# One weight split and its neighbours moved in the SwiGLU stages of a two-layer decoder trunk

## The chip, the cores and the metric

The kernel runs on one core of one Trainium2 chip. The metric is device time in microseconds for one execution. The program is one launch for the whole trunk.

## The reference, cut to what matters

```python
def swiglu_ffn(x, w_in, w_out):
    gate, up = jnp.split(x @ w_in, 2, axis=-1)
    return (jax.nn.silu(gate) * up) @ w_out

for i in range(DEPTH):                                    # DEPTH = 2
    x = x + 0.5 * swiglu_ffn(rms_norm(x, ffn1_norm[i]), ffn1_w_in[i], ffn1_w_out[i])
    xn = rms_norm(x, mix_norm[i])
    x = x + (pool_conv_mixer(xn, ...) if i % 2 == 0 else sgu_mixer(xn, ...))
    x = x + 0.5 * swiglu_ffn(rms_norm(x, ffn2_norm[i]), ffn2_w_in[i], ffn2_w_out[i])
return rms_norm(x, final_norm)
```

There are 256 tokens, the model width is 1024, and the inner width of a feed-forward part is 2816, so `w_in` is 1024 by 5632 and `w_out` 2816 by 1024. All data are float32. `pool_conv_mixer` takes, among other things, a mean over trailing windows of 2, 4, 8 and 16 tokens; near the start of the sequence the divisor is the smaller number of tokens that exist. The "pooling shares" are the reciprocals of these divisors.

## The kernel before, in words

There are six stages in a row, `k` = 0 to 5: ffn, pooling and convolution mixer, ffn, ffn, gating mixer, ffn. The four ffn stages, 0, 2, 3 and 5, run the same code.

**Slabs and splits.** Weights come from HBM in slabs of 128 by 2048 float32 (1 MB). To keep float32 accuracy, every operand of a product is split into a high and a low part, and each product is made of three (lines 1692 to 1694). ScalarE makes the high part of a slab, `w_hi` (`split`, line 737), then VectorE the low part, `w_lo` (`split`, line 1150), and TensorE waits for the second. Slab number `i` of the stage that starts at slab `b` is written `b + i`. Most slabs land in three raw buffers; six places of w_hi and w_lo are used in turn.

**Units.** An ffn stage has eleven units of 256 inner columns each, gate and up side by side in one row of 512 columns. Units 0 to 3, 6, 7 and 10 are plain (`unit` on TensorE): two slabs, and for each half `t` of the 128 tokens a row in bank `ga` (t = 0) or `ub` (t = 1). The other four come as two pairs (`seven`): their 2 by 2 blocks of products are made with seven products of block sums instead of eight. The pairs start at slab 6 (units 4 and 5 in the code's count) and slab 21 (units 8 and 9). The slabs of a pair lie in four "quads" (three in `scratch`, one in `gain`), and their sums and differences are formed there by VectorE (`weight_sum`, line 1408).

**Behind a row.** ScalarE takes the silu of the gate half (`gate_rows`, line 853 or 856), VectorE multiplies with the up half (`half`, through `product_rows`, line 1331 in stage 0 and 1335 elsewhere), which also frees the bank. VectorE transposes the result in blocks of 32 (`to_blocks`, line 1342). Four small DMAs on SyncE's queue then move the blocks to their turned places (`to_turn`, line 390, tile `xs`). From the turned block ScalarE makes the high part of the hidden activations (`hidden_hi`, line 864) and VectorE the low part (`hidden_lo`, line 1349). With these TensorE later multiplies the slabs of `w_out` into the banks `acc`.

**Order.** There is no scheduler. Each engine runs a list written out by hand, and semaphores join the lists. An engine that waits in one instruction does not get to the next one of its list. In this place the lists meet: TensorE makes the last product of the first pair (slab 18), unit 6 (slabs 19 and 20), the second pair's first product B11 (slab 21), then unit 7 (slabs 22 and 23). Unit 7 writes the bank `ga` that unit 6 has filled, so TensorE waits:

```python
pe.wait_ge(ga_free, f)          # f + 7: half(6, 0) is done
rows_in(n, 0, 0, ...)           # 12 products with slab b+22
pe.wait_ge(ub_free, f)          # half(6, 1) is done
rows_in(n, 1, 0).then_inc(slab_used, 1)
slab_ready(n + 1)               # low part of slab b+23
```

Slab b+21 is quad 0 and is loaded on SyncE's queue by `load_quad(0, w_in, 0, 8)`, ahead of `to_turn(d + 5)` (unit 4's blocks) and `to_turn(d + 6)` (unit 5's blocks).

Of the kernel before, what the change touches and what calls it, by code (L numbers as in the profile page):

```python
# [27 lines left out]
def hybrid_trunk(nc, x, ffn1_norm, ffn1_w_in, ffn1_w_out, mix_norm, ffn2_norm, ffn2_w_in, ffn2_w_out,  # L28
# [22 lines left out]
    SEVEN = (6, 21)  # L51
# [32 lines left out]
    for k, (kind, *_) in enumerate(stages):  # L84
        for i in range(slabs_of[kind]):
            n = base[k] + i
# [27 lines left out]
    with ExitStack() as ctx:  # L114
# [110 lines left out]
        def by_quarters(tile, slot):  # L225

            return tile[:, 2 * slot:2 * slot + 2, :].rearrange("p c (t a j) -> p (c t) a j", t=TT, a=4)
# [8 lines left out]
        def slab(n):  # L236

            if n in quad_of:
                return quads[QUAD_OF[quad_of[n][1]]]
            return raw[:, raw_of[n] % RAW, :]  # L240
# [474 lines left out]
        def _(act):  # L715
# [6 lines left out]
            def split(n):  # L722


                if n not in quad_of:
                    act.wait_ge(raw_landed[raw_of[n] % RAW], 32 * (raw_of[n] // RAW + 1))
                else:
                    p, what = quad_of[n]
                    if what in SUM_OF:
                        act.wait_ge(sum_ready, 3 * p + SUM_OF[what])  # L730
                    elif what == T3:
                        act.wait_ge(added_up, 16 * (p + 1))
                    else:
                        act.wait_ge(quad_landed[QUAD_OF[what]], 32 * (p + 1))
                if free_after[n]:
                    act.wait_ge(slab_used, free_after[n])
                act.activation(w_hi[:, slot_of[n], :], slab(n), ACT.Copy).then_inc(hi_split, 1)  # L737
# [120 lines left out]
            def hidden_hi(k, v):  # L858


                if v >= 4:
                    act.wait_ge(slab_used, base[k] + OUT_AT[v - 4] + 1)
                act.wait_ge(turn_landed, 64 * (ffn0[k] + v + 1))
                act.activation(by_quarters(act_hi, v % 4), turn, ACT.Copy).then_inc(h_hi_done, 1)  # L864

            def side_hi_of(k, j, t):

                if j == 0:
                    act.wait_ge(slab_used, sums_free[k])
                act.wait_ge(side_sum, 4 * (ffn0[k] // STEPS) + j + 1)  # L870
                act.activation(sums_hi[:, j, :, :], side[t].rearrange("p (a t) -> p a t", a=4), ACT.Copy,
                               scale=1.0 if j else -1.0).then_inc(side_hi, 1)
# [6 lines left out]
            def keep_first(k, z):  # L879

                if z == SEVEN[0]:
                    act.wait_ge(side_ready, 4 * (ffn0[k] // STEPS) + 4)
                act.wait_ge(slab_used, base[k] + z + B11 + 1)
                act.activation(side[0], bank_x[:, :], ACT.Copy).then_inc(kept, 1)
# [28 lines left out]
            def seven(k, z, v):  # L913

                n, p, f = base[k] + z, len(SEVEN) * (ffn0[k] // STEPS) + SEVEN.index(z), fill0[k]
                split(n + 7)
                if z == SEVEN[0]:
                    side_hi_of(k, 2, 0)
                    side_hi_of(k, 3, 1)
                keep_first(k, z)  # L920
                keep_in_gates(k, z, v, 1, T1, row[0])
                hidden_hi(k, v - 1)
                split(n + 8)
                split(n + 9)
                split(n + 10)
                split(n + 11)
                keep_in_gates(k, z, v, 0, T2, bank_x)
                split(n + 12)
                split(n + 13)
                gate_joined(0, p, k == 0)  # L930
                gate_joined(1, p, k == 0)
                gate_other(0, None, f + v + 1, side[0], k == 0)
                split(n + 14)
                hidden_hi(k, v)
                gate_other(1, n + T4 + 1, f + v + 1, bank_x, k == 0)

            for k, (kind, *_) in enumerate(stages):
                b, f = base[k], fill0[k]
# [8 lines left out]
                if kind == "ffn":  # L947
# [7 lines left out]
                    def gate_of(t, j, v, n):  # L955
                        gate_rows(t, b + n, r + j, f + v, ACT.Silu, scaled=late)
# [23 lines left out]
                    split(b + 12)  # L980
                    hidden_hi(k, 2)
                    seven(k, SEVEN[0], 4)
                    split(b + 21)
                    split(b + 22)
                    hidden_hi(k, 5)
                    gate_of(0, 4, 6, 19)
                    negate(p + 1)
                    gate_of(1, 4, 6, 19)
                    split(b + 23)
                    split(b + 24)  # L990
                    split(b + 25)
                    gate_of(0, 5, 7, 22)
# [15 lines left out]
                elif kind == "mix0":  # L1008
# [4 lines left out]
                    n = small[("hidden", k)]  # L1013
# [127 lines left out]
        def _(dve):  # L1141
# [5 lines left out]
            def split(n):  # L1147

                dve.wait_ge(hi_split, n + 1)
                dve.tensor_tensor(w_lo[:, slot_of[n], :], slab(n), w_hi[:, slot_of[n], :].bitcast(F32),  # L1150
                                  ALU.subtract).then_inc(lo_split, 1)
# [194 lines left out]
            def hidden_lo(k, v):  # L1346

                dve.wait_ge(h_hi_done, ffn0[k] + v + 1)
                dve.tensor_tensor(by_quarters(act_lo, v % 4), turn, by_quarters(act_hi, v % 4).bitcast(F32),  # L1349
                                  ALU.subtract).then_inc(h_done, 1)  # L1350
# [65 lines left out]
            def seven(k, z, v):  # L1416

                n, p, f, g = base[k] + z, len(SEVEN) * (ffn0[k] // STEPS) + SEVEN.index(z), fill0[k], gated0[k]
                late = k == 0
                if z == SEVEN[0]:  # L1420
                    side_sums(False)
                weight_sum(p, T2)
                split(n + 7)
                if z == SEVEN[0]:
                    side_lo(k, 2, 0)
                    side_lo(k, 3, 1)
                dve.wait_ge(kept, 3 * p + 1)
                join(p, n + B21 + 1, side[0], bank_z)
                hidden_lo(k, v - 1)
                split(n + 8)  # L1430
                split(n + 9)
                split(n + 10)
                weight_sum(p, T4)
                split(n + 11)
                dve.wait_ge(kept, 3 * p + 3)
                join(p, n + B22 + 1, sgh[:, :, 0, :], row[0].rearrange("p (a n) -> p a n", a=2))
                split(n + 12)
                join(p, n + T3 + 1, sgh[:, :, 1, :], bank_x.rearrange("p (a n) -> p a n", a=2))
                split(n + 13)
                for t in range(TT):  # L1440
                    dve.wait_ge(joined, 3 * p + 2 + t)
                    product_rows(t, g + 2 * v, late, sgh[:, 1, t, :])
                    to_blocks(t, f + v)
                dve.wait_ge(blocks_ready, TT * (ffn0[k] + v + 1))
                product_rows(0, g + 2 * v + 2, late, side[0][:, WIDTH:WIDE])
                split(n + 14)
                hidden_lo(k, v)
                product_rows(1, g + 2 * v + 2, late, bank_x[:, WIDTH:WIDE])
                to_blocks(0, f + v + 1)
                to_blocks(1, f + v + 1)  # L1450

            def shares():

                dve.wait_ge(consts, CONSTS)
                for g, w in enumerate(POOL_WINDOWS):
                    dve.tensor_scalar(share[:, g, :], cnt_i[:, :], float(w), None, ALU.min)\
                        .then_inc(share_done, 1)
                dve.wait_ge(share_done, G)
                dve.reciprocal(share[:, :, :], share[:, :, :]).then_inc(share_done, 1)
                dve.wait_ge(share_done, G + 1)  # L1460
                dve.tensor_copy(window[:, :, 0, 0:16], share[:, :, :]).then_inc(share_done, 1)

            for k, (kind, *_) in enumerate(stages):
                b, f, e = base[k], fill0[k], ffn0[k]
# [10 lines left out]
                if kind == "ffn":  # L1475
# [7 lines left out]
                    def half(v, t):  # L1483

                        dve.wait_ge(blocks_ready, TT * (e + v))
                        product_rows(t, g + 2 * v, late)
# [28 lines left out]
                    split(b + 12)  # L1515
                    blocks_of(3)
                    seven(k, SEVEN[0], 4)
                    split(b + 21)
                    split(b + 22)
                    weight_sum(p + 1, T1)  # L1520
                    half(6, 0)
                    half(6, 1)
                    split(b + 23)
                    blocks_of(6)
                    split(b + 24)
                    split(b + 25)
# [13 lines left out]
                    split(b + 38)  # L1540
                    nxt = b + 39
                    split_to(b + 39)
                    if k == 0:
                        shares()
                    hidden_lo(k, 10)
                    split_to(b + 40)
                elif kind == "mix0":
# [3 lines left out]
                    n = small["taps"]  # L1551
# [4 lines left out]
                    n = small["columns"]  # L1556
# [58 lines left out]
                    n = small["var"]  # L1615
# [5 lines left out]
                    n = small["spread"]  # L1621
# [15 lines left out]
                else:  # L1637
# [26 lines left out]
                    for half in range(2):  # L1664
                        for j in (2 * half, 2 * half + 1):
                            n = small[("spatial", j)]
# [450 lines left out]
```

## Time and profile before

| | |
|---|---|
| median of 3 runs | 887.66 us (886.03 to 887.9) |
| the profiled execution's own time | 887.28 us |
| its span, from the first to the last instruction | 885.5 us |
| TensorE (PE) busy | 98% of the span |
| VectorE (DVE) busy | 81% |
| ScalarE (ACT) busy | 56% |
| GpSimd (POOL) busy | 10% |
| all DMA, mean over the span | 215 GB/s |
| granted TensorE clock, mean | 0.997 |

Busy shares are averages over all stages. The time of the run is 1.8 us above the span; what the chip does before the first and after the last instruction lies there.

### The profile page before, as it was taken

To read this page: it belongs to the slowest core of one execution; us is meant where nothing else is said; L and a number is where in the kernel's file an instruction comes from. 1 tells how busy PE (TensorE), PEld (TensorE's weight loads), DVE (VectorE), ACT (ScalarE), POOL (GpSimd) and SP (SyncE) were. 2 spreads that over 40 slices of the span, in tenths; PEclk is the share of its full clock that TensorE was granted. 3 is DMA by queue.
4 is the path that set the end of the run, shared out by engine and by line. 5 is a ranking of instruction groups with operands and counts; after the bars stand their busy time and mean duration, and the time that the engine had idled before them with its cause. 6 is when DMAs were issued, how large, how long until landed. Compare 5 with 4: busy or idle time off the path is not lost.

```text
span 885.5 us, 10587 instructions
## 1 busy us (share of the span) xinstructions
PE 864.3 (98%) x4006; PEld 715.7 (81%) x4006; DVE 713.7 (81%) x726; ACT 499.7 (56%) x543; POOL 85.7 (10%) x78
## 2 busy tenths in 40 slices
PE   9999999989999999999999999999999999999997
PEld 8787878869778888788888887887899888887886
DVE  5988888768977989698769896987697668888884
ACT  7565475447864646564556465654654446546543
POOL 1000000038930000000020000000300000000000
PEclk9999999999999999999999999999999999999999
DMA  8974875664337964965868649657895658478551
GB/s 285 315 246 152 276 241 195 223 211 148 135 108 235 309 180 146 328 200 176 265 207 284 182 152 314 203 176 252 260 317 173 215 161 255 154 246 265 172 173 60
DMA packets 153979, 190.32 MB, mean 215 GB/s; under 512 B 8333, under 2 KB 137385, under 8 KB 152904
## 3 DMA queue, kind: packets, MB, share of 16 engines
q1 hardware_dynamic: 152184, 180.72, 62.4%
q0 software_dynamic: 1152, 8.39, 4.6%
q8 instruction: 32, 0.52, 0.2%
q10 hardware_dynamic: 592, 0.53, 0.2%
q14 instruction: 19, 0.16, 0.1%
HBM read 168.11 MB, written 1.05 MB: 191 GB/s over the span
## 4 chain that ended last, share of the span: by engine, by line
PE 53%; DVE 24%; DMA 6%; issue 5%; ACT 5%; POOL 3%; SPq 3%; POOLq 0%; ACTq 0%; DVEq 0%
DVE w_lo L1150 13%; PE acc L1692 6%; PE acc L1694 6%; PE acc L1693 6%; PE ga L1692 5%; PE ga L1694 5%; PE ga L1693 5%; DMA xs<-xs 5%; PE ub L1694 4%; PE ub L1692 4%; PE ub L1693 4%; ACT w_hi L737 3%; DVE xs L1342 2%; SPq L390 2%; DVE xs L1364 2%
## 5 line engine op out<-in xcount | busy, mean ns | idle before, releaser
L1150 DVE TENSOR_TENSOR w_lo<-raw,w_hi 128x2048 fp32r<-128x2048 f32 x111 | 253.7, 2292 | 29.6 <-ACT w_hi L737 29.3
L737 ACT ACTIVATE w_hi<-raw 128x2048 fp32r<-128x2048 f32 x119 | 226.5, 1909 | 15.5 <-DMA raw<-in_ffn_w_out_dram 8.1
L1692 PE MATMUL acc<-w_hi,act_hi 128*128 128x512 f32 x416 | 164.5, 395 | 5.2 <-DVE act_lo L1349 3.6
L1694 PE MATMUL acc<-w_hi,act_lo 128*128 128x512 f32 x416 | 162.5, 391 | 0.0
L1693 PE MATMUL acc<-w_lo,act_hi 128*128 128x512 f32 x416 | 162.3, 390 | 0.0
L1150 DVE TENSOR_TENSOR w_lo<-scratch,w_hi 128x2048 fp32r<-128x2048 f32 x48 | 109.0, 2285 | 8.8 <-ACT w_hi L737 8.7
L1692 PE MATMUL ga<-w_hi,xn_hi 128*128 128x512 f32 x256 | 101.8, 398 | 6.4 <-DVE sgh L1335 3.9
L1692 PE MATMUL ub<-w_hi,xn_hi 128*128 128x512 f32 x256 | 99.8, 390 | 0.3 <-DVE scratch L1321 0.3
L1694 PE MATMUL ga<-w_hi,xn_lo 128*128 128x512 f32 x256 | 99.8, 390 | 0.0
L1693 PE MATMUL ga<-w_lo,xn_hi 128*128 128x512 f32 x256 | 99.7, 390 | 0.0
L1694 PE MATMUL ub<-w_hi,xn_lo 128*128 128x512 f32 x256 | 99.7, 389 | 0.0
L1693 PE MATMUL ub<-w_lo,xn_hi 128*128 128x512 f32 x256 | 99.7, 389 | 0.0
L1692 PEld LDWEIGHTS acc<-w_hi,act_hi 128*128 128x128 f32 x416 | 78.4, 189 | 24.3 <-issue 6.3
L737 ACT ACTIVATE w_hi<-scratch 128x2048 fp32r<-128x2048 f32 x48 | 90.8, 1909 | 10.9 <-DVE scratch L1408 10.9
L1694 PEld LDWEIGHTS acc<-w_hi,act_lo 128*128 128x128 f32 x416 | 78.5, 189 | 16.5
L1693 PEld LDWEIGHTS acc<-w_lo,act_hi 128*128 128x128 f32 x416 | 78.6, 189 | 15.6
L864 ACT ACTIVATE act_hi<-xs 128x512 fp32r<-128x512 f32 x44 | 27.7, 629 | 86.2 <-DMA xs<-xs 86.2
L1692 PEld LDWEIGHTS ga<-w_hi,xn_hi 128*128 128x128 f32 x256 | 48.1, 188 | 19.8 <-issue 7.6
L1349 DVE TENSOR_TENSOR act_lo<-xs,act_hi 128x512 fp32r<-128x512 f32 x44 | 30.4, 690 | 35.6 <-ACT act_hi L864 35.6
L1692 PEld LDWEIGHTS ub<-w_hi,xn_hi 128*128 128x128 f32 x256 | 48.1, 188 | 11.0 <-DVE scratch L1321 0.7
L1694 PEld LDWEIGHTS ga<-w_hi,xn_lo 128*128 128x128 f32 x256 | 48.0, 188 | 10.2
L1694 PEld LDWEIGHTS ub<-w_hi,xn_lo 128*128 128x128 f32 x256 | 48.0, 188 | 10.0
(224 smaller groups left out, 1319.7 us busy)
## 6 DMA issues: line engine op xcount, KB each, us to landing
raw<-in_ffn_w_in_dram SPq DMA_DIRECT2D x108, 512.0 KB, 5.8
raw<-in_ffn_w_out_dram SPq DMA_DIRECT2D x88, 512.0 KB, 4.8
scratch<-in_ffn_w_in_dram SPq DMA_DIRECT2D x48, 512.0 KB, 6.9
xs<-xs SPq DMA_DIRECT2D x176, 64.0 KB, 2.6
gain<-in_ffn_w_in_dram SPq DMA_DIRECT2D x16, 512.0 KB, 5.7
scratch<-gain POOLq DMA_DIRECT2D x8, 1024.0 KB, 10.1
raw<-in_sgu_w_in_dram SPq DMA_DIRECT2D x16, 512.0 KB, 5.0
raw<-in_ab_w_in_dram SPq DMA_DIRECT2D x12, 512.0 KB, 5.3
```

What stands on the lines that cost most here:

```text
L390: sp.dma_start(turn_rows[:, a, :], block_rows[Q * a:Q * (a + 1)]).then_inc(turn_landed, 16)
L737: act.activation(w_hi[:, slot_of[n], :], slab(n), ACT.Copy).then_inc(hi_split, 1)
L864: act.activation(by_quarters(act_hi, v % 4), turn, ACT.Copy).then_inc(h_hi_done, 1)
L1150: dve.tensor_tensor(w_lo[:, slot_of[n], :], slab(n), w_hi[:, slot_of[n], :].bitcast(F32), ALU.subtract).then_inc(lo_split, 1)
L1342: dve.transpose(blocks[:, :, :, t, :].rearrange("p b c j -> p c b j"), sgh[:, 1, t, :].rearrange("p (c i b) -> p c b i", c=2, b=4))\
L1349: dve.tensor_tensor(by_quarters(act_lo, v % 4), turn, by_quarters(act_hi, v % 4).bitcast(F32), ALU.subtract).then_inc(h_done, 1)
L1364: dve.tensor_tensor(side[t].rearrange("p (a t) -> p a t", a=4), left, right, op).then_inc(side_step, 1)
L1692: pe.matmul(dst, s_hi, m_hi, start=start, stop=False, skip_group_check=onto)
L1693: pe.matmul(dst, s_hi, m_lo, start=False, stop=False, skip_group_check=onto)
L1694: return pe.matmul(dst, s_lo, m_hi, start=False, stop=stop, skip_group_check=onto)
```

## The change

Three things move; no operation is added or taken away.

1. In the first pair's code (`seven` with `z == SEVEN[0]`) both engines split slab b+21, the first slab of the second pair, right behind slab b+20. Before, that split stood after `seven`: on ScalarE behind `hidden_hi` of unit 4 and unit 5's second gate, on VectorE behind `hidden_lo` of unit 4, unit 5's second product and its two block transposes.
2. Slab b+23, the second of unit 7, is split earlier: on ScalarE ahead of `hidden_hi` of unit 5 and unit 6's gates, on VectorE between the two half products of unit 6 instead of behind both.
3. In stage 0 the pooling shares (six small VectorE instructions) are made in the second pair's code behind the split of slab b+35, and no longer near the stage's end, ahead of `hidden_lo` of unit 10.

```diff
@@ ScalarE, seven
                 gate_other(0, None, f + v + 1, side[0], k == 0)
                 split(n + 14)
+                if z == SEVEN[0]:
+                    split(n + 15)
                 hidden_hi(k, v)
                 gate_other(1, n + T4 + 1, f + v + 1, bank_x, k == 0)
@@ ScalarE, the stage
                     seven(k, SEVEN[0], 4)
-                    split(b + 21)
                     split(b + 22)
+                    split(b + 23)
                     hidden_hi(k, 5)
                     gate_of(0, 4, 6, 19)
                     negate(p + 1)
                     gate_of(1, 4, 6, 19)
-                    split(b + 23)
                     split(b + 24)
@@ VectorE, seven
                 product_rows(0, g + 2 * v + 2, late, side[0][:, WIDTH:WIDE])
                 split(n + 14)
+                if z == SEVEN[0]:
+                    split(n + 15)
+                elif k == 0:
+                    shares()
                 hidden_lo(k, v)
@@ VectorE, the stage
                     seven(k, SEVEN[0], 4)
-                    split(b + 21)
                     split(b + 22)
                     weight_sum(p + 1, T1)
                     half(6, 0)
+                    split(b + 23)
                     half(6, 1)
-                    split(b + 23)
                     blocks_of(6)
@@ VectorE, near the stage's end
                     split_to(b + 39)
-                    if k == 0:
-                        shares()
                     hidden_lo(k, 10)
```

The order of instructions on ScalarE in stage 2, from the end of the first pair: `w_hi<-scratch` at the first such place is slab b+21, the `w_hi<-raw` around it are b+22 and b+23, `act_hi` is `hidden_hi` (first unit 4, then unit 5), `sgh<-ga` and `sgh<-ub` are unit 6's gates, `scratch<-scratch` is the negation of a weight sum. Before:

```order
L864 ACTIVATE act_hi<-xs 128x512
L911 ACTIVATE sgh<-tp 128x256
L737 ACTIVATE w_hi<-scratch 128x2048
L737 ACTIVATE w_hi<-raw 128x2048
L864 ACTIVATE act_hi<-xs 128x512
L856 ACTIVATE sgh<-ga 128x256
L877 ACTIVATE scratch<-scratch 128x2048
L856 ACTIVATE sgh<-ub 128x256
L737 ACTIVATE w_hi<-raw 128x2048
```

With the change:

```order
L737 ACTIVATE w_hi<-scratch 128x2048
L864 ACTIVATE act_hi<-xs 128x512
L911 ACTIVATE sgh<-tp 128x256
L737 ACTIVATE w_hi<-raw 128x2048 x2
L864 ACTIVATE act_hi<-xs 128x512
L856 ACTIVATE sgh<-ga 128x256
L877 ACTIVATE scratch<-scratch 128x2048
L856 ACTIVATE sgh<-ub 128x256
```

One split now stands ahead of each of the two `act_hi` copies that wait for turned blocks.

The same place on VectorE in stage 2 (`act_lo` is `hidden_lo`, first unit 4, then unit 5; `sgh<-ga` is `half(6, 0)`, `sgh<-ub` is `half(6, 1)`; `scratch<-scratch` is `weight_sum`). Before:

```order
L1349 TENSOR_TENSOR act_lo<-xs,act_hi 128x512
L1335 TENSOR_TENSOR sgh<-tp,sgh 128x256
L1342 STREAM_TRANSPOSE xs<-sgh 128x2x4x32 x2
L1150 TENSOR_TENSOR w_lo<-scratch,w_hi 128x2048
L1150 TENSOR_TENSOR w_lo<-raw,w_hi 128x2048
L1408 TENSOR_TENSOR scratch<-scratch 128x2048
L1335 TENSOR_TENSOR sgh<-ga,sgh 128x256
L1335 TENSOR_TENSOR sgh<-ub,sgh 128x256
L1150 TENSOR_TENSOR w_lo<-raw,w_hi 128x2048
L1349 TENSOR_TENSOR act_lo<-xs,act_hi 128x512
```

With the change:

```order
L1151 TENSOR_TENSOR w_lo<-scratch,w_hi 128x2048
L1350 TENSOR_TENSOR act_lo<-xs,act_hi 128x512
L1336 TENSOR_TENSOR sgh<-tp,sgh 128x256
L1343 STREAM_TRANSPOSE xs<-sgh 128x2x4x32 x2
L1151 TENSOR_TENSOR w_lo<-raw,w_hi 128x2048
L1409 TENSOR_TENSOR scratch<-scratch 128x2048
L1336 TENSOR_TENSOR sgh<-ga,sgh 128x256
L1151 TENSOR_TENSOR w_lo<-raw,w_hi 128x2048
L1336 TENSOR_TENSOR sgh<-ub,sgh 128x256
L1350 TENSOR_TENSOR act_lo<-xs,act_hi 128x512
```

`half(6, 0)` has one slab split fewer ahead of it, counted from unit 4's `hidden_lo`, and the split of b+23 has changed places with `half(6, 1)`.

VectorE near the end of stage 0, with the shares in the last rows but two; the last row is `hidden_lo` of unit 10. Before:

```order
L1331 SCALAR_TENSOR_TENSOR sgh<-ub,rstd,sgh 128x256
L1342 STREAM_TRANSPOSE xs<-sgh 128x2x4x32
L1150 TENSOR_TENSOR w_lo<-raw,w_hi 128x2048 x2
L1456 TENSOR_SCALAR share<-cnt_i 128x16 x4
L1459 RECIPROCAL share<-share 128x64
L1461 COPY scratch<-share 128x4x16
L1349 TENSOR_TENSOR act_lo<-xs,act_hi 128x512
```

With the change they stand in the second pair's code, behind slab b+35 and ahead of `hidden_lo` of unit 8:

```order
L1151 TENSOR_TENSOR w_lo<-raw,w_hi 128x2048
L1461 TENSOR_SCALAR share<-cnt_i 128x16 x4
L1464 RECIPROCAL share<-share 128x64
L1466 COPY scratch<-share 128x4x16
L1350 TENSOR_TENSOR act_lo<-xs,act_hi 128x512
```

The six small instructions have moved up by one half of a pair, one plain unit and the last loads of the stage.

## Rows read from the trace of the kernel before

**Rows 1.** The page, part 1: busy time, share, instructions.

```profile
PE 864.3 (98%) x4006; PEld 715.7 (81%) x4006; DVE 713.7 (81%) x726; ACT 499.7 (56%) x543; POOL 85.7 (10%) x78
```

**Rows 2.** Waits of PE, whole span: total us, times, longest us.

```profile
PE ga L1692 <- DVE sgh L1335: 3.9, 3, 1.5
PE acc L1692 <- DVE act_lo L1349: 3.6, 2, 2.4
...
PE ga L1692 <- DVE w_lo L1150: 0.8, 4, 0.2
```

**Rows 3.** Timeline of PE: start, length, instruction, [idle before, releaser].

```profile
111.52 0.47 PE L1692 MATMUL ga<-w_hi,xn_hi 128*128 128x512 f32 x1 [1.06 <-DVE sgh L1331]
...
182.68 0.47 PE L1692 MATMUL acc<-w_hi,act_hi 128*128 128x512 f32 x1 [2.42 <-DVE act_lo L1349]
...
370.76 0.47 PE L1692 MATMUL ga<-w_hi,xn_hi 128*128 128x512 f32 x1 [1.08 <-DVE sgh L1335]
...
373.61 0.39 PE L1692 MATMUL ub<-w_hi,xn_hi 128*128 128x512 f32 x1
...
802.51 0.47 PE L1692 MATMUL ga<-w_hi,xn_hi 128*128 128x512 f32 x1 [1.49 <-DVE sgh L1335]
```

**Rows 4.** Timeline of DVE in stage 2, 360 to 375 us.

```profile
361.50 0.69 DVE L1349 TENSOR_TENSOR act_lo<-xs,act_hi 128x512 fp32r<-128x512 f32 x1 [3.43 <-ACT act_hi L864]
...
363.58 2.29 DVE L1150 TENSOR_TENSOR w_lo<-scratch,w_hi 128x2048 fp32r<-128x2048 f32 x1
...
368.00 2.28 DVE L1408 TENSOR_TENSOR scratch<-scratch 128x2048 f32<-128x2048 f32 x1
370.20 0.42 DVE L1335 TENSOR_TENSOR sgh<-ga,sgh 128x256 f32<-128x256 f32 x1
...
374.33 2.29 DVE L1150 TENSOR_TENSOR w_lo<-raw,w_hi 128x2048 fp32r<-128x2048 f32 x1 [1.31 <-ACT w_hi L737]
```

**Rows 5.** Timeline of ACT in stage 2, the same stretch.

```profile
360.84 0.63 ACT L864 ACTIVATE act_hi<-xs 128x512 fp32r<-128x512 f32 x1 [5.09 <-DMA xs<-xs]
...
367.81 0.64 ACT L864 ACTIVATE act_hi<-xs 128x512 fp32r<-128x512 f32 x1 [2.46 <-DMA xs<-xs]
368.35 0.36 ACT L856 ACTIVATE sgh<-ga 128x256 f32<-128x256 f32 x1
370.31 1.91 ACT L877 ACTIVATE scratch<-scratch 128x2048 f32<-128x2048 f32 x1 [1.60 <-DVE scratch L1408]
```

**Rows 6.** DMA issued between 350.77 and 350.90 us: size, us to landing.

```profile
scratch<-in_ffn_w_in_dram SPq DMA_DIRECT2D x1, 512.0 KB, 6.2
```

**Rows 7.** DMA issued between 358.37 and 358.50 us, the same view.

```profile
raw<-in_ffn_w_in_dram SPq DMA_DIRECT2D x1, 512.0 KB, 5.4
```

**Rows 8.** Timelines of ACT in stage 0 (first row) and stage 5.

```profile
110.33 0.46 ACT L853 ACTIVATE sgh<-ga,rstd 128x256 f32<-128x256 f32 x1
...
792.59 0.63 ACT L864 ACTIVATE act_hi<-xs 128x512 fp32r<-128x512 f32 x1 [5.50 <-DMA xs<-xs]
...
800.14 0.37 ACT L856 ACTIVATE sgh<-ga 128x256 f32<-128x256 f32 x1
```

**Rows 9.** Second pair, stage 0: timelines of POOL, DVE, ACT.

```profile
154.84 0.20 POOL L596 MEMSET scratch<- 128x120 f32 x1
...
165.37 0.69 DVE L1349 TENSOR_TENSOR act_lo<-xs,act_hi 128x512 fp32r<-128x512 f32 x1 [4.15 <-ACT act_hi L864]
...
180.56 0.63 ACT L864 ACTIVATE act_hi<-xs 128x512 fp32r<-128x512 f32 x1 [2.08 <-DMA xs<-xs]
...
180.72 0.40 DVE L1456 TENSOR_SCALAR share<-cnt_i 128x16 f32<-128x16 int32 x4
...
181.85 0.68 DVE L1349 TENSOR_TENSOR act_lo<-xs,act_hi 128x512 fp32r<-128x512 f32 x1
```

**Rows 10.** Stretch around the place in stage 2: busy us by engine, clock, DMA.

```profile
355.90:376.70 20.80, 19.53 (x86) 15.53 (x84) 14.07 (x12) 11.80 (x11) 0.87 (x1) 1.00 0.99 327
```

**Rows 11.** DMA issued between 782.12 and 782.30 us, stage 5.

```profile
scratch<-in_ffn_w_in_dram SPq DMA_DIRECT2D x1, 512.0 KB, 6.8
```

## The prediction

> **What bounds the kernel now.** The page's busy shares come first [rows 1]: PE is busy for 98% of the span, VectorE (DVE) for 81%, ScalarE (ACT) for 56%. Moving work on DVE or ACT can pay only where PE stands still, so the next view is PE's waits [rows 2]. Three of its lines touch the change. PE waits 3.9 us, in three waits, for half products of the unscaled form (stages 2, 3 and 5); stage 0 has the same wait with the scaled product, 1.06 us [rows 3]. It waits four times for a low part ahead of bank `ga`, 0.8 us in all: one per ffn stage, the wait for slab b+23. And it waits 2.42 us at the end of stage 0 for `hidden_lo` of unit 10 [rows 3].
>
> Then stage 2 in detail. PE restarts at 370.76 after 1.08 idle, so it was free at 369.68; its releaser is `half(6, 0)` [rows 3]. The timeline of DVE shows why [rows 4]: DVE stands idle for 3.43 us until 361.50, and from there works without a gap through `hidden_lo` of unit 4, a product, two transposes, the splits of b+21 (363.58) and b+22 and the weight sum (368.00), and reaches `half(6, 0)` only at 370.20. Its gate was done at 368.35 + 0.36 = 368.71 [rows 5]. So `half(6, 0)` stood about 1.5 us behind DVE's own list, with 3.43 us of idle time just ahead of that list.
>
> **Part 1, the split of b+21.** It costs 2.2 us of DVE from start to start (2.29 with its tail) and 1.91 of ACT, like every 2048-wide copy there. Nothing is saved; it moves into idle time, if its data are there. The second half of quad 0 is issued at 350.8 and lands 6.2 us later [rows 6], at 357.0. ACT is idle from 355.75 to 360.84, 5.09 us, waiting for the turned block [rows 5], so its copy can run from 357.1 to 359.0, and DVE's from 359.1 to 361.3. `hidden_lo` of unit 4 starts at 361.50 as before: it fits with 0.2 us to spare. DVE then goes from the transposes straight to b+22 at 363.6, to the weight sum at 365.8, and is free at 368.0.
>
> Now ACT is what is late. Its gate of unit 6 ends at 368.71, because the gate stands behind `hidden_hi` of unit 5, which waits until 367.81 for its turned block [rows 5]. Those four DMAs start when unit 5's transposes are done, and these don't move. So `half(6, 0)` starts at 368.8 and ends at 369.2, and with the 0.14 us that PE takes to restart before (370.20 + 0.42 to 370.76) PE could go at 369.4. It is free at 369.7: the wait of 1.08 goes.
>
> The Trainium skill (TensorE: Matmul & The Clock Gate, "Architectural detail: the array is 16× 32×32, not 1× 128×128") says that ScalarE's and VectorE's queues are strict FIFO, which speaks against a full gain: unit 6's gate cannot pass the waiting copy. If it could, stage 0's 1.06 and what is left in stages 3 and 5 would go too, 1.4 us more. The trace agrees with the rule: in rows 5 the gate starts only 0.54 us after the copy that had waited 2.46.
>
> **Part 2, the split of b+23.** On ACT it now stands ahead of that waiting `hidden_hi`. The slab's second half is issued at 358.4 and lands 5.4 us later [rows 7], at 363.8; the copy ends at 365.8, inside the 2.46 us for which ACT waits until 367.81 [rows 5], so it delays nothing. (The place it writes is that of slab 18, and that of b+21 is slab 16's; PE is done with both before unit 6.) On DVE it runs from 369.2 to 371.4 and then `half(6, 1)` until 371.8. PE needs `half(6, 1)` for bank `ub`, 2.85 us after it starts `ga` (370.76 and 373.61) [rows 3], at about 372.5. What was late, b+23's low part at 374.33 + 2.29 = 376.6 [rows 4], is ready five us earlier: the four waits of 0.2 go, 0.8 us in all [rows 2]. If that cover were gone, the cost would be at most the 2.2 us of one split per stage.
>
> **The other three stages.** In stage 0 unit 6's gate itself ends late, at 110.33 + 0.46 = 110.79 [rows 8], because the turned block lands later there. `half(6, 0)` (0.48 scaled) ends at 111.4, and PE restarts at 111.5 as before [rows 3]: no gain. In stage 5 the gate ends at 800.51 [rows 8], `half(6, 0)` at 801.04, PE at 801.18; it is free at 802.51 - 1.49 = 801.02 [rows 3]. So 0.16 stays and 1.33 goes. Stage 3 repeats stage 5: 3.9 less 1.08 and 1.49 leaves 1.3 us, of which I let 0.15 stay. Together 1.08 + 1.33 + 1.2 = 3.6 us.
>
> **Part 3, the shares.** Near the end of stage 0 DVE makes them from 180.72 to 181.94, and `hidden_lo` of unit 10 follows at 181.85 though its copy on ACT started at 180.56 [rows 9]. In stage 2 `hidden_lo` starts 0.66 us after that copy does (360.84 and 361.50) [rows 4, 5], which would be 181.22 here. So 0.63 us of the 2.42 go; the rest is the landing of the block itself. At the new place DVE is idle for 4.15 us ahead of 165.37 [rows 9], which hides the 1.2 us. The shares also wait for GpSimd's fills of the windows, done at 155.04 [rows 9]; without the idle time they would put `hidden_lo` of unit 8 off by 1.2 us at most.
>
> **Sum.** 3.6 + 0.8 + 0.6 = 5.0 us, and 887.28 - 5.0 = 882.3. The profiled execution is 0.4 us below the median of the runs shown, so 882.5 is what I give. What PE gains is kept if later work moves with it: loads, splits and turned blocks behind this place are all started by PE's or DVE's own steps, and DVE reaches unit 7's part nearly 5 us earlier than before.
>
> **Rivals.** *A, the turned block takes the place of the wait.* DMA is busy at a share of 0.99 in this stretch [rows 10], so its landings can move. In stage 0 the gate ends 0.33 us after PE is free (110.79 and 111.52 - 1.06), in stage 2 0.97 before (368.71 and 369.68) [rows 3, 5, 8]. If unit 5's block comes by this difference, 1.3 us, later in stages 2, 3 and 5, `half(6, 0)` is where it was, and only parts 2 and 3 pay: 887.3 - 1.4 = 885.9. For it: stage 0. Against it: the loads issued ahead of the block are the same as before.
>
> *B, the end of a stage takes some back.* At two stage ends, 0 and 3, PE waits for unit 10's `hidden_lo`, 3.6 us [rows 2]. If landings there stay at their times while PE comes earlier, the gains of these stages (0.8 and 1.4) are waited away: 884.5. Against it: that block's DMAs start from PE's own last rows.
>
> *C, stage 0 gains too.* If its block lands as in the other stages, 1.06 more goes: 881.2.
>
> *D, slower: the early split holds up the turned block.* Quad 0's landing now decides when ACT may take up `hidden_hi` of unit 4, unit 5's gate and with them DVE's transposes, the next block and unit 6's gate. Room is 0.2 us in stage 2. In stage 5 quad 0 is issued at 782.1 and lands 6.8 later [rows 11], at 788.9; ACT is done at 790.9 and DVE at 793.2, and `hidden_lo` is due at 792.59 + 0.66 = 793.25 [rows 8]: no room at all. Each us that quad 0 lands later, in all four stages, costs 4 us, after 0.8 for the rooms and PE's 0.3 in stage 2: the change is 4L - 0.8 - 5.0. It turns at L = 1.45 us; at 2 us the time is 889.5. Against it: quad 0 is issued ahead of everything that moves, and block and quad share one queue, so they tend to be late together.
>
> *E, nothing changes*, because the reordered lists meet another wait at the same place: 887.3. Against it: in rows 4 and 5 both engines have the idle time that is to be filled.
>
> **How the numbers follow.** My forecast, 4 to 6 us less, has a chance of 0.62; A 0.12, B 0.10, C 0.08, D 0.05, E 0.03. The range reaches from C with a little scatter, 880.8, to A, 885.9; half of A, D and E lie outside, some 0.15. A measurement of this kernel can tell about 0.2%, 1.8 us, from no change, which puts the border at 885.9. Faster: forecast, B, C and half of A, 0.86; the same: the rest of A and E, 0.09; slower: D, 0.05.
>
> **What would show it.** In the trace after: DVE's split of b+21 sits in the idle time ahead of `hidden_lo` of unit 4, and that idle time falls from 3.4 us to 1.5 or less in two pieces; PE's wait for `half(6, 0)` is gone or under 0.3 us in stages 2, 3 and 5 and stays near 1.1 in stage 0; the four waits of 0.2 are gone; the wait of 2.42 falls to about 1.8. The prediction is wrong if `hidden_lo` of unit 4 comes later after unit 4's block than 0.7 us (D), if PE's waits at `ga` stay because ACT's gate ends later (A), or if the waits at the stage ends grow (B).

## The result, and the profile after

| | before | changed |
|---|---|---|
| median | 886.16 us (10 runs, 883.82 to 887.9) | 880.23 us (10 runs, 877.67 to 883.7) |
| ratio to before | 1 | 0.9936 (0.9918 to 0.9954) |
| profiled execution | 887.28 us, span 885.5 | 882.08 us, span 880.3 |
| mean granted clock | 0.997 | 0.995 |

The ratio makes 5.7 us (4.1 to 7.3) less. The forecast gain of 5.0 us lies inside that interval. The time forecast, 882.5, is 2.3 us too high, and the median lies 0.6 us below the range.

The page's busy shares are as before [rows 1], since no operation was added or taken away:

```profile
PE 863.2 (98%) x4006; PEld 717.2 (81%) x4006; DVE 714.6 (81%) x726; ACT 500.6 (57%) x543; POOL 86.1 (10%) x78
```

PE's waits, in the columns of [rows 2]. Of its three lines, that for the unscaled half product and that for `w_lo` at `ga` are gone. The one for unit 10's low part has grown:

```profile
PE acc L1694 <- DVE act_lo L1350: 5.1, 2, 3.1
PE ga L1694 <- DVE sgh L1332: 1.9, 2, 1.2
```

PE's timeline at the places of [rows 3]. In stage 0 the wait ahead of unit 7 stays (1.25). In stage 2 no wait is listed. The ends of stages 0 and 3 show 3.09 and 1.97, where 2.42 and 1.22 [rows 2, 3] had been:

```profile
109.96 0.47 PE L1694 MATMUL ga<-w_hi,xn_hi 128*128 128x512 f32 x1 [1.25 <-DVE sgh L1332]
...
181.33 0.47 PE L1694 MATMUL acc<-w_hi,act_hi 128*128 128x512 f32 x1 [3.09 <-DVE act_lo L1350]
...
367.82 0.39 PE L1696 MATMUL tp<-w_hi,xn_lo 128*128 128x512 f32 x1
368.29 0.47 PE L1694 MATMUL ga<-w_hi,xn_hi 128*128 128x512 f32 x1
...
615.55 0.47 PE L1694 MATMUL acc<-w_hi,act_hi 128*128 128x512 f32 x1 [1.97 <-DVE act_lo L1350]
```

DVE in stage 2, which answers to [rows 4]. The split of b+21 (357.76) stands in what had been idle time, and 1.14 + 0.25 us of that are left. `half(6, 0)` (367.72) follows the weight sum and now waits 0.84 us, for ACT:

```profile
357.76 2.29 DVE L1151 TENSOR_TENSOR w_lo<-scratch,w_hi 128x2048 fp32r<-128x2048 f32 x1 [1.14 <-ACT w_hi L737]
360.31 0.69 DVE L1350 TENSOR_TENSOR act_lo<-xs,act_hi 128x512 fp32r<-128x512 f32 x1 [0.25 <-ACT act_hi L864]
...
364.60 2.28 DVE L1409 TENSOR_TENSOR scratch<-scratch 128x2048 f32<-128x2048 f32 x1
367.72 0.42 DVE L1336 TENSOR_TENSOR sgh<-ga,sgh 128x256 f32<-128x256 f32 x1 [0.84 <-ACT sgh L856]
368.06 2.28 DVE L1151 TENSOR_TENSOR w_lo<-raw,w_hi 128x2048 fp32r<-128x2048 f32 x1
370.26 0.42 DVE L1336 TENSOR_TENSOR sgh<-ub,sgh 128x256 f32<-128x256 f32 x1
```

ACT in the same stretch, which answers to [rows 5]. The copy of b+21 starts at 355.81, that of b+23 at 362.88. Unit 6's gate (367.26) stands right behind the copy that waited 1.92 us for its turned block, and decides when `half(6, 0)` starts:

```profile
355.81 1.92 ACT L737 ACTIVATE w_hi<-scratch 128x2048 fp32r<-128x2048 f32 x1 [1.51 <-DMA scratch<-in_ffn_w_in_dram]
359.64 0.63 ACT L864 ACTIVATE act_hi<-xs 128x512 fp32r<-128x512 f32 x1 [1.92 <-DMA xs<-xs]
...
362.88 1.92 ACT L737 ACTIVATE w_hi<-raw 128x2048 fp32r<-128x2048 f32 x1 [0.52 <-DMA raw<-in_ffn_w_in_dram]
366.72 0.63 ACT L864 ACTIVATE act_hi<-xs 128x512 fp32r<-128x512 f32 x1 [1.92 <-DMA xs<-xs]
367.26 0.37 ACT L856 ACTIVATE sgh<-ga 128x256 f32<-128x256 f32 x1
```

At the end of stage 0 [rows 9] the shares are out of the way: they run at 159.10, in DVE's idle time, and `hidden_lo` of unit 10 starts 0.66 us after its copy on ACT does. But that copy itself waits 3.91 us for the turned block:

```profile
159.10 0.40 DVE L1461 TENSOR_SCALAR share<-cnt_i 128x16 f32<-128x16 int32 x4
...
179.83 0.63 ACT L864 ACTIVATE act_hi<-xs 128x512 fp32r<-128x512 f32 x1 [3.91 <-DMA xs<-xs]
...
180.49 0.69 DVE L1350 TENSOR_TENSOR act_lo<-xs,act_hi 128x512 fp32r<-128x512 f32 x1 [2.25 <-ACT act_hi L864]
```

Where the time came from is best read from PE's own positions. Both programs have the same 4006 products in one order, so each can be set beside its twin. The table gives by how much the changed kernel is ahead (start of a product before, less start of the same product after). The last column compares a second profile of each kernel (886.16 and 877.03 us, below).

```
PE's lead of the changed kernel, us        first profiles    second profiles
stage 0, unit 7's first row (ga)           1.75 to 1.56      -0.14 to 0.41
stage 0, unit 7's next bank ga (b+23)      1.53 to 2.01       0.38 to 0.92
stage 0, the end's wait                    2.02 to 1.35       0.94 to 1.70
   and the 5 us behind it                  1.35 to 1.36       1.70 to 3.28
stage 2, unit 7's first row                1.47 to 2.47       3.12 to 4.76
stage 2, b+23                              2.51 to 2.97       4.78 to 5.24
stage 2, the end                           3.00 to 3.36       5.28 to 6.32
stage 3, unit 7's first row                3.35 to 4.66       6.18 to 7.42
stage 3, b+23                              4.66 to 5.13       7.45 to 7.92
stage 3, the end's wait                    5.15 to 4.39       7.94 to 7.39
   and the 2.5 us behind it                4.39 to 2.79       7.39 to 7.39
stage 5, unit 7's first row                2.96 to 4.68       7.43 to 8.64
stage 5, b+23                              4.70 to 5.17       8.62 to 9.13
last product                               5.20               9.14
```

The seven places that the forecast names as gains in parts 1 and 2 (three first rows, four times b+23) add up to 5.9 us in the first pair of profiles and 6.1 in the second. What makes 5.2 or 9.1 of it lies elsewhere, above all at the ends of the stages. In the first pair the changed kernel loses 0.7 and 0.8 us in the waits at the ends of stages 0 and 3 and 1.6 behind the second of them; 1.2 us that it had gained by 80 us (a wait of 0.96 that the first profile before shows and its second does not) make up for part of that. In the second pair it is the kernel before that loses, 0.8 us in the first end's wait, 1.6 behind it and 1.0 at the end of stage 2.

### The profile page after: what moved, and what is told of

Same layout as the page of the kernel before. It is cut to its first block, busy times and chain, and to the rows that moved or that the text cites. A ratio compares the mean times of both kernels' runs of the same rounds, so it can differ in the third digit from the quotient of the medians.

```text
span 880.3 us, 10587 instructions
## 1 busy us (share of the span) xinstructions
PE 863.2 (98%) x4006; PEld 717.2 (81%) x4006; DVE 714.6 (81%) x726; ACT 500.6 (57%) x543; POOL 86.1 (10%) x78
## 4 chain that ended last, share of the span: by engine, by line
PE 69%; DVE 16%; ACT 4%; issue 3%; DMA 3%; POOL 3%; SPq 2%; POOLq 0%; ACTq 0%; DVEq 0%
DVE w_lo L1151 8%; PE acc L1694 7%; PE acc L1696 7%; PE acc L1695 7%; PE ga L1694 7%; PE ga L1696 7%; PE ga L1695 7%; PE ub L1696 6%; PE ub L1694 6%; PE ub L1695 6%; PE tp L1696 2%; PE tp L1694 2%; PE tp L1695 2%; DMA xs<-xs 2%; ACT w_hi L737 2%
## 5 line engine op out<-in xcount | busy, mean ns | idle before, releaser
L1695 PEld LDWEIGHTS ub<-w_lo,xn_hi 128*128 128x128 f32 x256 | 48.1, 188 | 9.8
```

The lines of the kernel that those rows point to most:

```text
L1695: pe.matmul(dst, s_hi, m_lo, start=False, stop=False, skip_group_check=onto)
```

## The experiments

All kernels compute the whole reference. Ratios are to the kernel before, run on the same chip in the same rounds.

**1. Part 1 alone.** Against the kernel before, the same edit in ACT's and DVE's code:

```diff
@@ seven
                 split(n + 14)
+                if z == SEVEN[0]:
+                    split(n + 15)
@@ the stage
                 seven(k, SEVEN[0], 4)
-                split(b + 21)
                 split(b + 22)
```

> Part 1 alone: slab b+21 is split ahead of the turned block, everything else as before. Theory 1 (VectorE's list made PE wait at unit 7's first row): PE's waits there go in stages 2, 3 and 5 (1.08, 1.37 and 1.49 us before) and stay near 1.1 in stage 0; 3.6 to 4.5 us less than the kernel before, ratio about 0.995 to 0.996. Rival (the two splits share the gain about equally, the wait only moves to the low part of slab b+23): the 0.2 us waits at b+23 grow to 1 us or more and the gain is under 2 us.

Measured: 880.94 us (6 runs) beside 886.13; ratio 0.9949 (0.993 to 0.9967), 4.5 us less. PE's waits at unit 7 are at most 0.1 in stages 2, 3 and 5, as expected, and 0.69 in stage 0, where about 1.1 was expected. The waits for `w_lo` at `ga` are gone too, though b+23 stands where it stood. These are its PE waits, and DVE's split of b+23 in stage 2. It waits 1.31 us for ACT's copy and ends at 372.54, just before PE starts on that slab at 372.59:

```profile
PE acc L1694 <- DVE act_lo L1350: 2.3, 2, 1.8
PE ga L1694 <- DVE sgh L1332: 1.4, 2, 0.7
```

```profile
370.25 2.29 DVE L1151 TENSOR_TENSOR w_lo<-raw,w_hi 128x2048 fp32r<-128x2048 f32 x1 [1.31 <-ACT w_hi L737]
```

What follows: part 1 brings most of the gain, and takes part 2's four waits with it, because DVE comes to b+23 one split earlier, if only just in time in stage 2.

**2. Part 2 alone.** Against the kernel before:

```diff
@@ ScalarE
                 split(b + 22)
+                split(b + 23)
                 hidden_hi(k, 5)
...
                 gate_of(1, 4, 6, 19)
-                split(b + 23)
@@ VectorE
                 half(6, 0)
+                split(b + 23)
                 half(6, 1)
-                split(b + 23)
```

> Part 2 alone: slab b+23 is split between the two half products, slab b+21 stays behind the turned block. Theory 1: PE's four waits of 1.06 to 1.49 us at unit 7's first row stay, the four waits of 0.2 us for b+23 go; by those gaps 0.8 us less, by the positions of PE's products after such a wait (0.36 to 0.57 us each, found by laying the two traces side by side) 2.0 us less. If only 0.8 shows in the positions too, the extra is not the restart after a wait but something else in that execution.

Measured: 884.56 us (12 runs) beside 886.13; ratio 0.9982 (0.9964 to 0.9999), 1.6 us less (0.1 to 3.2). The waits for the half product stay at 1.11, 1.43, 1.25 and 1.14, in the four stages. No line for `w_lo` at `ga` is left:

```profile
PE ga L1692 <- DVE sgh L1335: 3.8, 3, 1.4
PE ga L1692 <- DVE sgh L1331: 1.8, 2, 1.1
```

What follows: by itself part 2 pays, by PE's positions beside the kernel before, 0.47 or 0.48 us at each of its four places. That is 1.9 in all, as expected, and more than twice the 0.8 us that the listed waits come to. The time alone could not tell the two apart. Part 2 adds nothing that can be measured to part 1 (0.9949 and 0.9936, overlapping intervals).

**3. Part 3 alone.** Against the kernel before, ACT unchanged, and on DVE:

```diff
@@ seven
                 split(n + 14)
+                if z == SEVEN[1] and k == 0:
+                    shares()
                 hidden_lo(k, v)
@@ the stage
                 split_to(b + 39)
-                if k == 0:
-                    shares()
                 hidden_lo(k, 10)
```

> Part 3 alone: the shares at their new place. Theory 1: at the end of stage 0 the low part of unit 10 starts 0.66 us after its copy on ScalarE instead of 1.29, so 0.6 us of the stage's end go; the time moves by less than a measurement of this kernel can tell (ratio 0.998 to 1.001). Rival (the shares cost as much at the new place): the low part of unit 8 comes later than 0.7 us after its copy.

Measured: 885.35 us (12 runs) beside 886.13; ratio 0.9998 (0.9985 to 1.0011). The low part of unit 10 starts 0.66 us after its copy, as expected, and that of unit 8 0.67, so the rival is out. The 0.63 us were not seen in the time; they lie inside the interval, and stay open. The wait at the end of stage 0 was 1.84 here.

**4. Unit 6's gate ahead of the waiting copy.** Against the changed kernel, ACT alone:

```diff
                 split(b + 23)
-                hidden_hi(k, 5)
                 gate_of(0, 4, 6, 19)
+                hidden_hi(k, 5)
                 negate(p + 1)
```

> The changed kernel, and on ScalarE unit 6's first gate ahead of the copy of unit 5's turned block. Theory 1 (in stage 0 the gate stands behind a copy that waits for its DMA): the wait of 1.25 us at unit 7's first row in stage 0 goes as well, about 1.2 to 1.5 us less than the changed kernel, ratio to the kernel before about 0.992. Rival (VectorE's list is still what is late there): the wait stays above 1 us and the time is that of the changed kernel.

Measured: 877.9 us (6 runs) beside 886.13; ratio 0.9911 (0.989 to 0.9931). That is 2.2 us below the changed kernel by the two ratios, where 1.2 to 1.5 were expected; their intervals overlap a little. In stage 0 PE's wait of 1.25 ahead of unit 7 is gone. By PE's positions beside the first profile after, unit 7 gives 1.8 us: 1.1 in stage 0 (where a wait of 0.14 for bank `ub` comes up instead), and 0.3 each in stages 2 and 3, where the last 0.08 and 0.06 went. The rest arises elsewhere. ACT in the changed kernel (first fence) and here (second):

```profile
108.23 0.63 ACT L864 ACTIVATE act_hi<-xs 128x512 fp32r<-128x512 f32 x1 [3.27 <-DMA xs<-xs]
108.77 0.46 ACT L853 ACTIVATE sgh<-ga,rstd 128x256 f32<-128x256 f32 x1
```

```profile
106.09 0.46 ACT L853 ACTIVATE sgh<-ga,rstd 128x256 f32<-128x256 f32 x1
109.47 0.63 ACT L864 ACTIVATE act_hi<-xs 128x512 fp32r<-128x512 f32 x1 [2.93 <-DMA xs<-xs]
```

The gate, whose data had been there, ran 2.7 us earlier, and the copy still waited for its block. So what kept stage 0's wait was the gate's place in ACT's list, as the prediction's working has it. This agrees with the rule cited there from the Trainium skill (TensorE: Matmul & The Clock Gate, "Architectural detail: the array is 16× 32×32, not 1× 128×128"): ScalarE's queue is strict FIFO. This version has the lowest median of all.

**5. Quad 0 late on purpose.** Against the changed kernel, on SP's queue:

```diff
                     sp.wait_ge(lo_split, b + z + T4 + 1)
-                    load_quad(0, w_in, 0, 8)
                     load_quad(2, w_in, 0, 9)
+                    load_quad(0, w_in, 0, 8)
                     to_turn(d + 5)
```

> The changed kernel with the two quads of the second pair loaded in the other order: the first slab (quad 0) is loaded behind quad 2, so that it lands about 2.8 us later. Theory 1 with rival D of the prediction (the early split holds up the turned block when its data are late): ScalarE's split of b+21 ends about 3 us later, the low part of unit 4 comes more than 2 us after its copy could have started, and PE's waits at unit 7's first row come back, 2.4 to 3.9 us in each of the four stages; 10 us or more above the changed kernel, 6 us or more above the kernel before, and more where the clock drops behind such waits. Rival (the landing of quad 0 does not matter, since the split only fills idle time): the time of the changed kernel within 2 us.

Measured: 890.78 us (10 runs) beside 885.87; ratio 1.0057 (1.0036 to 1.0078), 5.0 us slower than before. PE's waits at unit 7 are 2.50, 2.25, 1.68 and 2.29, three of them shorter than the 2.4 to 3.9 expected, and the loss against the kernel before is less than the 6 us expected. Rival D's chain is to be seen in stage 2, against the rows of ACT and DVE after. PE itself runs 0.8 us later than there. The copy of b+21 starts 3.41 us later (359.22 for 355.81), `hidden_hi` of unit 4 stands behind it without a wait, the next block's copy is 2.95 later (369.67 for 366.72), and so is PE (371.25 for 368.29). ACT:

```profile
359.22 1.92 ACT L737 ACTIVATE w_hi<-scratch 128x2048 fp32r<-128x2048 f32 x1 [4.13 <-DMA scratch<-in_ffn_w_in_dram]
361.04 0.61 ACT L864 ACTIVATE act_hi<-xs 128x512 fp32r<-128x512 f32 x1
...
369.67 0.63 ACT L864 ACTIVATE act_hi<-xs 128x512 fp32r<-128x512 f32 x1 [4.14 <-DMA xs<-xs]
```

PE's timeline, and PE and the clock in the stretch just behind that wait (columns of [rows 10]):

```profile
371.25 0.47 PE L1694 MATMUL ga<-w_hi,xn_hi 128*128 128x512 f32 x1 [2.25 <-DVE sgh L1336]
```

```profile
372.70:376.10 3.40, 3.40 (x9) 2.64 (x8) 3.40 (x6) 3.40 (x2) 0.87 (x1) 0.51 1.04 419
```

What follows: with quad 0 late by L = 3.41 - 0.8 = 2.6 us (stage 2), D's formula gives 4 x 2.6 - 0.8 - 5.0 = 4.6 us slower, and 5.0 was measured. The agreement of the sum is partly luck. By PE's positions beside the first profile after, the four waits cost 7.6 us and not 4 x 2.6 = 10.4. Half-speed stretches of 3.41 us, such as the window shows, stand behind the waits of 2.50, 2.25 and 2.29 and cost 1.6 us each, 4.9 in all. The formula had no term for these.

**6. The turned block ahead of the second slab's load at a stage's end.** Against the changed kernel, on SP's queue, in `first_loads`:

```diff
                 for j in range(2):
...
                         load_rows(base[k] + j, sgu_w_in[0], j, pair(D, WIDTH))
-                if turned is not None:
-                    to_turn(turned)
+                    if j == 0 and turned is not None:
+                        to_turn(turned)
```

> The changed kernel, and the last turned block of each ffn stage goes onto SyncE's queue ahead of the next stage's second slab instead of behind it. Theory 2 (the executions differ by the waits at the stage ends, which come from that block landing behind 2 MB of loads, and by the half clock behind the long ones): PE's waits for the low part of unit 10 in stages 0 and 3 (3.09 and 1.97 us in the changed kernel's profile) fall below 1 us, no stretch at half clock follows, 3 to 5 us less than the changed kernel, and its runs lie closer together. Rival (the slab that is put off is then late): a new wait of PE at the start of the next stage, no gain.

Measured: 890.78 us (12 runs) beside 885.87; ratio 1.0043 (1.0022 to 1.0065). The first half of the theory held in part: the stage-end wait fell from 1.97 us to nothing in stage 3, but in stage 0 only to 1.32, and not below 1. The rest failed. There is no gain, the runs lie no closer together (6.0 us from the lowest to the highest, as with the changed kernel), and half-speed stretches are there, because the put-off slab took the place of those waits, as the rival has it. Its copy waits 3.23 us for the load (ACT), DVE stands 4.30 ahead of its low part and with it ahead of the norm, and PE waits 3.16 for the normed rows. PE's waits, then ACT, DVE and PE:

```profile
PE tp L1768 <- DVE xs L1201: 10.3, 4, 3.3
```

```profile
183.19 1.92 ACT L737 ACTIVATE w_hi<-raw 128x2048 fp32r<-128x2048 f32 x1 [3.23 <-DMA raw<-in_ab_w_in_dram]
```

```profile
185.14 2.29 DVE L1151 TENSOR_TENSOR w_lo<-raw,w_hi 128x2048 fp32r<-128x2048 f32 x1 [4.30 <-ACT w_hi L737]
```

```profile
191.23 0.64 PE L1768 MATMUL tp<-ident,xs 128*128 128x128 f32 x2 [3.16 <-DVE xs L1201]
```

**7. Both of these edits.** The diffs of 4 and 6 together.

> Both: unit 6's first gate ahead of the copy of unit 5's block, and the last turned block ahead of the second slab. If the two do not touch each other: the gain of the gate (1.5 to 2.3 us) on top of that of the turned block, 874 to 875 us, ratio to the kernel before 0.986 to 0.988.

Measured: 888.61 us (12 runs) beside 885.87; ratio 1.0025 (1.0007 to 1.0043), a clear miss. The three waits for the normed rows are there again (2.86, 3.21, 3.46). It is 1.6 us below experiment 6 by the ratios, whose intervals overlap. By PE's positions the gate's step pays 0.9 us of that, at unit 7 in stages 0, 2 and 5.

**8. The kernel before once more,** for a second profile.

> The kernel before once more, for a second profile. Theory 2 (what differs between executions of one kernel are the waits at the stage ends and the half clock behind the long ones): the four waits at unit 7's first row repeat within 0.5 us and the four of 0.2 within 0.1, while the waits for unit 10's low part (2.42 and 1.22 us in the first profile) differ by 0.5 us or more, and a stretch at half clock stands behind those of about 2 us and more. Rival: the waits at unit 7 scatter as much.

Measured: 886.16 us; a further run on the same chip took 885.54. Waits at unit 7: 1.55, 1.40, 1.13 and 1.24; for `w_lo` at `ga`: 0.26, 0.20, 0.19 and 0.23; at the ends of stages 0, 2 and 3: 2.33, 0.68 and 0.76. Those at unit 7 repeat as expected. The miss is at the ends: the waits of 2.42 and 1.22 differ by 0.09 and 0.46, and not by 0.5 or more; only stage 2's, which was 0.07, differs by 0.61. A stretch at half clock stands behind the one of 2.33, as expected.

**9. The changed kernel once more,** likewise.

> The changed kernel once more, for a second profile. Theory 2: no wait above 0.3 us at unit 7's first row in stages 2, 3 and 5 and one of 0.4 to 1.3 in stage 0; the waits for unit 10's low part (3.09 and 1.97 us in the first profile) come out otherwise, and the span with them. Rival: they repeat, and the change itself has made the stage ends longer.

Measured: 877.03 us, 5.1 below its own first profile. Waits at unit 7: 1.00, 0, 0 and 0.03; at the ends of stages 0, 2 and 3: 1.57, 0 and 1.30. So the waits at unit 7 repeat within 0.5 us in both kernels. Those at the stages' ends don't in the changed kernel, where they differ by up to 1.5 us; in the kernel before they differ by up to 0.6. The window behind the ends' waits, first after, then here:

```profile
182.60:186.00 3.40, 3.40 (x10) 2.62 (x9) 2.24 (x2) 0.00 (x0) 0.00 (x0) 0.50 0.81 235
616.10:619.50 3.40, 3.40 (x9) 2.67 (x8) 2.29 (x1) 0.39 (x1) 0.00 (x0) 0.50 1.02 368
```

```profile
179.90:183.30 3.40, 3.39 (x15) 2.81 (x16) 2.42 (x2) 0.94 (x1) 0.00 (x0) 1.00 1.04 302
611.70:615.10 3.40, 3.40 (x15) 2.85 (x16) 2.45 (x2) 0.92 (x1) 0.00 (x0) 1.00 0.95 297
```

PE is "busy" for all of both stretches, but at the granted clock of 0.50 (1.2 GHz) it gets through 9 or 10 products instead of 15.

## Why the prediction was right about the gain and wrong about the time

**Part 1: right.** Its chain came out step by step. The split lies in the idle time ahead of `hidden_lo`, of which 1.39 us are left in two pieces (forecast: at most 1.5). The waits of 1.08, 1.37 and 1.49 are 0.08, 0.06 and 0. Stage 0's stays, at 1.25 (forecast: near 1.1; 1.00 in the second profile, 0.69 in experiment 1), and experiment 4 shows why: the gate behind the waiting copy. In positions the three first rows of unit 7 give 4.0 us in the first pair of profiles and 4.1 in the second, for 3.6 forecast.

**Part 2: right in kind, mis-sized.** The term "the four waits of 0.2 go, 0.8 us in all" measured 1.9 us in the first pair of profiles and 2.0 in the second: each of the four places gives 0.46 to 0.54. A listed idle time is not what such a wait costs. PE before (first fence, experiment 8) and after (second, experiment 9), at the same products of stage 2:

```profile
375.29 0.39 PE L1694 MATMUL ub<-w_hi,xn_lo 128*128 128x512 f32 x1
375.87 0.50 PE L1692 MATMUL ga<-w_hi,xn_hi 128*128 128x512 f32 x1 [0.20 <-DVE w_lo L1150]
376.20 0.39 PE L1693 MATMUL ga<-w_lo,xn_hi 128*128 128x512 f32 x1
```

```profile
370.51 0.39 PE L1696 MATMUL ub<-w_hi,xn_lo 128*128 128x512 f32 x1
370.74 0.39 PE L1694 MATMUL ga<-w_hi,xn_hi 128*128 128x512 f32 x1
370.96 0.39 PE L1695 MATMUL ga<-w_lo,xn_hi 128*128 128x512 f32 x1
```

Undisturbed, products start 0.23 us apart, though each is shown 0.39 long. The idle time is counted from the shown end, so it took 0.58 us from start to start, 0.35 more than undisturbed, for a listed 0.20; and the next product came 0.33 after that, another 0.1. The Trainium skill says of this (Perfetto Trace Analysis, "Tensor Engine Instruction (MATMUL, LD_WEIGHTS)") that the profiler estimates a matmul's end. Rows of 0.39 us that start every 0.23 fit with that; no run here shows how the end is made. Experiment 1 adds that these 2 us are not part 2's own: part 1 removes these waits as well, so the two overlap in what they pay: either alone removes them. (Slabs 2 to 33 of an ffn stage use five of the six places in turn, so b+23 is written where b+18 was, as the prediction has it.)

**Part 3: size not shown.** The low part does start 0.66 us after its copy instead of 1.29, as forecast, and the shares cost nothing at their new place. The gain of 0.63 can't be told from 0 by experiment 3. The forecast that the wait of 2.42 falls to 1.8 failed in the first profile (3.09) and came out in the second (1.57). The landing of the block varies by more than that from one execution to the next.

**The sum: right in size, by errors that cancel in part.** At unit 7 the change brings 5.9 and 6.1 us by positions, where 3.6 + 0.8 = 4.4 stood; part 3's 0.6 isn't visible. 5.7 us (4.1 to 7.3) were measured in all, for 5.0.

**The step that failed: the level, and with it the term of 0.8.** The time was missed by 2.3 us, 1.3 of it in the level and 0.9 in the gain. For the level, the prediction put the 5.0 us on one profiled execution: "887.28 - 5.0 = 882.3. The profiled execution is 0.4 us below the median of the runs shown, so 882.5 is what I give." The median of ten runs of the kernel before is 886.16, 1.5 us below that of the three. (The rounds of the experiments agree, with 886.13 from 23 runs and 885.87 from 29.) From it, the same 5.0 us give 881.2, inside the range. For the gain, the medians differ by 5.9 us, where 5.0 stood. The term that was too small is part 2's: 0.8, which measured 1.9 and 2.0. Either miss alone would have left the time inside the range. The low end was taken "from C with a little scatter, 880.8". The scatter isn't little: ten runs of the changed kernel reach from 877.7 to 883.7. The profiles show one place where it comes from; how much of it isn't shown. PE's wait at the end of stage 0 was 2.42, 2.33, 2.83 and 1.84 us in kernels that differ from the kernel before at most in parts 2 or 3, and 3.09, 1.57, 1.78 and 2.00 in four profiles with part 1 (after, 9, 1 and 4). At the end of stage 3 it was from 0.1 to 2.1. The longer of them cost another 1.6 us behind them, by PE's positions, through the clock.

**The rivals.** A fell: the waits for the half product are gone or at most 0.1 in stages 2, 3 and 5 in four profiles with part 1 (after, 9, 1 and 4). B came true in the first profile, where the ends' waits grew by 0.67 and 0.75, and which the table has as 0.7 and 0.8 given back, and in the second at stage 3 alone, by 0.54, while stage 0's fell. Over the four profiles without part 1 and the four with it, the mean wait is 2.36 and 2.11 at the end of stage 0, and 1.32 and 1.15 at that of stage 3. So no growth shows, though eight profiles can't rule out a small one. C did not come: stage 0 kept 1.25 and 1.00, and in experiment 1 0.69. D did not happen (`hidden_lo` of unit 4 starts 0.66 or 0.67 us after its copy in all four stages), and experiment 5 shows that its chain is real and what sets it off. E fell.

**What stays open.** Why PE's wait for the last turned block of a stage is up to 1.5 us longer in one execution than in another (3.09 and 1.57 in the same kernel). In experiment 6, with a slab's load put behind the block, the copy at the end of stage 0 waits 1.42 us for it instead of 3.91 or 2.88. So the loads ahead of it are part of the cause of the wait; their share in the scatter wasn't settled, since the runs of experiment 6 scatter as much.

## What to carry to other kernels

Ahead of an engine that is late, look in its list for idle time that waits on something unrelated, and move work into it; then look at once for the next engine in line, since a ready instruction behind a waiting one is the next stall (experiment 4, one line moved, 1.8 us by PE's positions). Size a wait of PE by the start-to-start distance of its products beside an undisturbed pair, not by the listed idle time. And ask how far the kernel's own times scatter, and which wait does it, before a range of a few us is put around one profile.

## What the runs showed of the hardware

Short waits of PE were followed by a stretch at half the granted clock, 3.41 us long in 14 cases and 6.83 in one. In eleven profiles PE stood still 16 times for 1.97 to 3.46 us between the first product and the last. Behind 15 of these the clock fell to 0.50: it began 0 to 1.4 us after PE had restarted, and in one case (3.46 in experiment 7) already during the wait. Behind one wait of 3.21 us, in experiment 7, it did not fall. Behind the waits of 1.84 us and less it never did. A fall of 3.41 us cost 1.6 us by PE's positions (twice in the table, three times in experiment 5). So the waits of 1.97 and 2.33 us cost 1.7 to 1.8 times what they list, and that of 3.09 some 1.5 times.
